# Eight-core trunk step: constant rows repeated between output-projection units, residual turned two groups at a time, vector blocks spread anew

## The chip, the cores and the metric

The kernel runs on the 8 cores of one Trainium2 chip (cores 0 to 3 and 4 to 7 each on a die). No core talks to another; each reads all of the weights. The metric is the device time of the slowest core in microseconds.

## What is computed

Two layers on 128 context tokens and 256 latent tokens of width 2048. Cut to what matters here:

```
for layer in (0, 1):
    shift, scale, gate = split(silu(cond) @ ada_w[layer] + ada_b[layer])     # three vectors of 2048
    h = rms_norm(x, norm_g[layer]) * (1 + scale) + shift
    if layer == 0:                                    # attention
        qa, ka, va, qb, kb, vb, z = split(h @ attn_w_in)
        y = concat(attention_a(qa, ka, va), attention_b(qb, kb, vb)) * silu(z)
        out = y @ attn_w_out                          # "output projection"
    else:                                             # convolution
        a, g, z = split(h @ conv_w_in)
        u = depthwise_conv(a * sigmoid(g)) + dw_b
        y = silu(layer_norm(u, ln_g, ln_b)) * silu(z)
        out = y @ conv_w_out
    x = x + gate * out
result = rms_norm(x, final_g)
```

Everything is float32. Where it is needed a product is made of three fp32r products: high by high, high by low, low by high, with w_hi = w rounded and w_lo = w - w_hi.

## The kernel before

**Data.** Each core owns 128 tokens (`residual`, called x in the code) and streams all weights from HBM in loads of 1 MB. A load of kind "w" is a *unit*: 4 row tiles of 128 by 512 columns of a weight matrix, numbered u = 0 to 131. A load of kind "m" or "a" is a *vector block*: a piece of ada_w, multiplied by the conditioning vector. `PLAN` is a string with one letter for each of the 228 loads, and it is the order of the loads; all of them go through one ring of `RAW` = 8 slots in SBUF (`w_raw`), so load number i can be issued only when load i - 8 has been used.

**The engines.** SyncE issues the loads in order (`feed` in the sync block, L361), each behind a wait that its slot is free. For a unit, ScalarE rounds each half of the load to `w_hi` (L775), VectorE subtracts it into `w_lo` (L1043), and TensorE does 12 matmuls (L508 to L510). The calls `feed(u)` on ScalarE and VectorE mean: split all units below u that aren't split yet. Each engine works through its own list in the order in which the program writes it; `feed` only says how far ahead of the next step the splitting has come. A vector block needs TensorE alone: 4 groups of columns in `vec_acc` (L440); `unit(u)` first does every vector block that PLAN puts ahead of it.

**The place of the change.** Units 52 to 67 are the output projection of layer 0 (U_O = 52), unit 68 is the first of the convolution layer (U_GLU = 68). The heads of the attention run beside units 43 to 60. Around unit 67 stands this sequence:

1. Units 64 to 67 finish the four column groups of the projection. After each, VectorE adds gate times the product to x (`update`, L1245 and L1247, counted by the semaphore `x_done`), and ScalarE squares it for the norm (L937).
2. After the fourth, SyncE, which has waited for `x_done` to be 4, issues two small loads (`in_dw_b`, L398) and only then the load of unit 68 and later ones (L361). What it has issued ahead of that wait are the vector blocks that PLAN puts between units 67 and 68.
3. TensorE does those vector blocks (seven before the change), then repeats four constant rows over the partitions (`repeat_row`, L536: two halves of ln_b, two of final_g, four matmuls each), which ScalarE stores (`store_rows`, L876). Then it turns x (L685: x times the diagonal matrix `rstd_diag`, made by VectorE at L1260), in four groups "x1" of four tiles.
4. For each group VectorE makes h from it (L1264), ScalarE rounds it (`h_hi`, L949), VectorE makes `h_lo` (L1269), and between the first groups the units 68 and 69 are split. In the convolution layer the second half of every unit is multiplied unsplit (L498).

Of the kernel before, what the change touches and what calls it, by code (L numbers as in the profile page):

```python
# [58 lines left out]
U_Z, U_Q, U_O, U_GLU, U_CZ, U_P = (GROUPS * c for c in (C_Z, C_Q, C_O, C_GLU, C_CZ, C_P))  # L59


M_PER = KT // 2
PLAN = "m" * 10 + ("ww" + "m" * 8) * 2 + "ww" + "m" * 6 + "ww" + "aaaa" + "wa" * 12 + "w" * 12 + "wwa" * 4 + "www"
PLAN += "wawaa" * 9 + "waw" + "wwwww" + "a" * 7 + "wwwa" * 9 + "w" * 37
A_SCALE1, A_END = KT, 4 * KT
assert PLAN.count("m") == M_PER * GROUPS and PLAN.count("a") == A_END and PLAN.count("w") == W_UNITS

# [2 lines left out]
REP = 32  # L70
# [8 lines left out]
def blocks_before(u):  # L79

    place = [i for i, kind in enumerate(PLAN) if kind == "w"][u] if u < W_UNITS else len(PLAN)
    return sum(kind != "w" for kind in PLAN[0:place])

# [17 lines left out]
for _k in range(HEADS + 2):  # L101
# [4 lines left out]
    SIDE_USES += [(n, i) for n, i in (("s", _k), ("pt", _k - 1), ("yt", _k - 2), ("o", _k - 1)) if 0 <= i < HEADS]  # L106
    if _k >= HEADS:
        SIDE_USES.append(("ln_g", _k - HEADS))
SIDE_USES += [("shift1", 0)] + [("ln_b", j) for j in range(2)] + [("fin_g", j) for j in range(2)] + [("x1", g) for g in range(4)]


LATE = [(10, "u", 0), (18, "u", 1), (21, "c", 0), (26, "u", 2), (29, "c", 1), (33, "u", 3), (37, "c", 2), (41, "c", 3)]
# [11 lines left out]
def hybrid_trunk(nc, x_seq, cache_k, cache_v, smalls, mods, ada_w, ada_b, weights, rpb_rows,  # L124
                 ln_g, ln_b, dw_b, final_g, y_out, k_new, v_new):
    ctx = ExitStack()
    with ctx:
# [283 lines left out]
        def _(pe):  # L411
            made = [0]

            def fill(name, i):

                n = made[0]
                assert SIDE_USES[n] == (name, i), (SIDE_USES[n], name, i)
                made[0] += 1
                if n >= SIDES:
                    pe.wait_ge(side_free[n % SIDES], n // SIDES)  # L420
                return side[:, n % SIDES]
# [22 lines left out]
            def vectors_to(u):  # L444
                vectors(blocks_before(u))
# [85 lines left out]
            def repeat_row(name, i, j, at=0):  # L531

                bank = fill(name, j)
                for h in range(2):
                    row = ln_rows[at:at + 1, i, h * FOLD + j * N:h * FOLD + (j + 1) * N]
                    end = pe.matmul(bank[h * OUT:(h + 1) * OUT], ones[at:at + 1, 0:OUT], row, start=True, stop=True)  # L536
                end.then_inc(side_ready, 1)
# [111 lines left out]
            for k in range(HEADS + 2):  # L649
# [13 lines left out]
                if k >= HEADS:  # L663

                    pe.wait_ge(lng_in, 16)
                    repeat_row("ln_g", 0, k - HEADS)
            for u in range(FIRST_HEAD + HEADS + 2, U_GLU):
                if u == SHIFT1_AT:
                    columns("shift1", 0, V_SHIFT1, pick_of[:])
                unit(u)  # L670
            vectors_to(U_GLU)

            pe.wait_ge(lnb_in, 16)
            for j in range(2):
                repeat_row("ln_b", 1, j)
            pe.wait_ge(fg_in, 16)
            for j in range(2):
                repeat_row("fin_g", 1, j, REP)

            pe.wait_ge(diag_ready, 4)  # L680
            for g in range(4):
                bank = fill("x1", g)
                for i in range(4):
                    f = 4 * g + i
                    end = pe.matmul(bank[:, i * P:(i + 1) * P], x[:, f * P:(f + 1) * P], diag[:, 0],  # L685
                                    start=True, stop=True)
                end.then_inc(side_ready, 1)
# [70 lines left out]
        def _(act):  # L758
# [23 lines left out]
            def load_root():  # L782

                act.activation(small[:, 40:41], ones[:, 0:1], ACT.Sqrt)
# [88 lines left out]
            def store_rows(name, j, to):  # L873

                bank = wait_side(act, name, j)
                act.activation(to[:, j * N:(j + 1) * N], bank, ACT.Copy).then_inc(free(name, j), 1)  # L876
# [53 lines left out]


            load_root()
            for j in range(4):
                feed(min(U_O + 14 + j, U_GLU))
                act.wait_ge(x_done, j + 1)
                act.drain()
                last = act.activation(tmp[:, 0], x[:, j * N:(j + 1) * N], ACT.Square, accum_out=small[:, 8 + j:9 + j])  # L937
            last.then_inc(sq_done, 1)
            root(1, small[:, 13:14])

            act.wait_ge(v_sent, 16)
            for j in range(2):
                store_rows("ln_b", j, lnb)
            for j in range(2):
                store_rows("fin_g", j, fing)
            act.drain().then_inc(fing_ready, 1)
            for g in range(4):
                act.wait_ge(h1_full, g + 1)
                act.activation(h_hi[:, 4 * g:4 * g + 4], h1[:, 4 * g:4 * g + 4], ACT.Copy).then_inc(h1h_ready, 1)  # L949
# [76 lines left out]
        def _(dve):  # L1026
# [231 lines left out]
            dve.tensor_reduce(small[:, 12:13], small[:, 8:12], mybir.AxisListType.X, ALU.add)  # L1258
            rstd(1, small[:, 12:13], small[:, 13:14])
            dve.tensor_scalar(diag[:, 0], ident, small[:, 13:14], None, ALU.mult).then_inc(diag_ready, 1)  # L1260
            for g in range(4):
                bank = wait_side(dve, "x1", g)
                for f in range(4 * g, 4 * g + 4):
                    last = dve.tensor_scalar(h1[:, f], bank[:, f % 4 * P:(f % 4 + 1) * P], gain[:, 1, f:f + 1],  # L1264
                                             shift[:, 1, f:f + 1], ALU.mult, ALU.add)
                last.then_inc(free("x1", g), 1)
                dve.drain().then_inc(h1_full, 1)
                dve.wait_ge(h1h_ready, g + 1)
                dve.tensor_tensor(h_lo[:, 4 * g:4 * g + 4], h1[:, 4 * g:4 * g + 4],  # L1269
                                  h_hi[:, 4 * g:4 * g + 4].bitcast(F32), ALU.subtract).then_inc(h1_ready, 1)  # L1270
                if g < 2:
                    feed(U_GLU + g + 1)

            def glu(j):

# [231 lines left out]
```

## Time and profile before

| | us |
|---|---|
| median of 3 runs | 751.08 (750.9 to 752.98) |
| the profiled execution | 754.16 |
| its span on the slowest core (core 3) | 752.4 |
| spans of the 8 cores | 745.5 to 752.4 |
| busy on core 3: TensorE / VectorE / ScalarE | 642.4 / 360.7 / 272.6 |
| moved by DMA | 246.07 MB, mean 327 GB/s |

The profile is of one execution, on its slowest core. Its span runs from the first to the last instruction; the execution's time is 1.8 us longer than that span. A row of the timeline gives the start, the length, the engine, the line and what is written and read, with the idle time ahead of it in brackets and what ended it. A row of a window gives the length of the window, the busy time of each engine, the clock granted to TensorE (1.00 is 2.4 GHz, 0.50 is 1.2 GHz), the busy share of the DMA engines and GB/s.

### The profile page before, as it was taken

What the parts mean: (1) busy time and instruction counts of PE and PEld (TensorE: products, weight loads), DVE (VectorE), ACT (ScalarE), POOL (GpSimd) and SP (SyncE); (2) the same over time, 40 slices, a digit from 0 to 9 for tenths busy, and PEclk for the clock granted to TensorE, in tenths of its full rate; (3) what the DMA queues carried; (4) which work ended last, traced back from release to release, by engine and by line L of the source; (5) the groups of instructions that cost most, each with busy time, mean ns of one, the idle gap of its engine ahead of it and who ended that gap; (6) DMA issues with size and microseconds to landing.
All of it is one profiled execution on the core that took longest, in us unless ns stands there. A gap on an engine that the chain in (4) does not pass through costs nothing.

```text
span 752.4 us, 8386 instructions; the slowest of 8 cores (745.5 to 752.4 us)
## 1 busy us (share of the span) xinstructions
PE 642.4 (85%) x3234; PEld 397.8 (53%) x3234; DVE 360.7 (48%) x518; ACT 272.6 (36%) x415; POOL 14.5 (2%) x24
## 2 busy tenths in 40 slices
PE   2888787699999997878889999977799998898865
PEld 0454435376676784555555565634355554465433
DVE  1031422434233785576455454752627887984102
ACT  3450302344342864544535434532432323212101
POOL 0001101100000000000000000000000000000001
PEclk9999587799999999989988999997899999999999
DMA  9999999999999999999999999999799999999995
GB/s 268 340 335 334 338 338 339 336 334 339 330 337 338 325 316 337 336 332 335 326 336 311 328 333 345 334 338 341 261 319 335 338 337 342 333 338 338 337 335 190
DMA packets 34785, 246.07 MB, mean 327 GB/s; under 512 B 3949, under 2 KB 3981, under 8 KB 5303
## 3 DMA queue, kind: packets, MB, share of 16 engines
q1 hardware_dynamic: 34410, 244.95, 97.4%
q8 instruction: 26, 0.43, 0.2%
q10 hardware_dynamic: 336, 0.59, 0.2%
q14 instruction: 13, 0.11, 0.1%
HBM read 244.41 MB, written 0.85 MB: 326 GB/s over the span
## 4 chain that ended last, share of the span: by engine, by line
PE 47%; DMA 34%; DVE 11%; ACT 3%; DVEq 2%; ACTq 2%; issue 1%; SPq 0%
DMA w_raw<-in_weights 25%; PE acc L508 9%; PE acc L510 8%; PE acc L509 8%; PE vec_acc L440 6%; DMA w_raw<-in_mods 5%; DVE work L1295 4%; DVE conv_t L1297 3%; PE acc L498 3%; DVE w_lo L1043 3%; PE acc L491 2%; DMA w_raw<-in_ada_w 2%; DMA params_and_consts<-in_smalls 2%; PE side L558 2%; ACT w_hi L775 2%; ACTq L891 2%
## 5 line engine op out<-in xcount | busy, mean ns | idle before, releaser
L1043 DVE TENSOR_TENSOR w_lo<-w_raw,w_hi 128x1024 fp32r<-128x1024 f32 x168 | 198.7, 1225 | 126.1 <-ACT w_hi L775 122.6
L775 ACT ACTIVATE w_hi<-w_raw 128x1024 fp32r<-128x1024 f32 x168 | 169.7, 1052 | 204.5 <-DMA w_raw<-in_weights 193.5
L440 PE MATMUL vec_acc<-w_raw,cond_cols 128*32 128x512 f32 x768 | 101.3, 628 | 14.9 <-DMA w_raw<-in_mods 7.2
L508 PE MATMUL acc<-w_hi,h_hi 128*128 128x512 f32 x192 | 87.8, 457 | 22.5 <-DVE w_lo L1043 21.1
L508 PE MATMUL acc<-w_hi,seq_hi 128*128 128x512 f32 x160 | 67.8, 424 | 15.5 <-DVE w_lo L1043 15.5
L510 PE MATMUL acc<-w_hi,h_lo 128*128 128x512 f32 x192 | 77.8, 405 | 0.0
L509 PE MATMUL acc<-w_lo,h_hi 128*128 128x512 f32 x192 | 77.7, 405 | 0.0
L508 PEld LDWEIGHTS acc<-w_hi,h_hi 128*128 128x128 f32 x192 | 37.4, 195 | 59.9 <-DVE w_lo L1043 30.0
L509 PE MATMUL acc<-w_lo,seq_hi 128*128 128x512 f32 x160 | 65.7, 411 | 0.0
L510 PE MATMUL acc<-w_hi,seq_lo 128*128 128x512 f32 x160 | 65.5, 409 | 0.0
L498 PE MATMUL acc<-w_raw,h 128*128 128x512 f32 x128 | 61.8, 606 | 0.0
L508 PEld LDWEIGHTS acc<-w_hi,seq_hi 128*128 128x128 f32 x160 | 31.8, 198 | 37.1 <-DVE w_lo L1043 23.3
L440 PEld LDWEIGHTS vec_acc<-w_raw,cond_cols 128*32 128x32 f32 x768 | 18.3, 110 | 61.7 <-issue 35.1
L491 PE MATMUL acc<-w_raw,y_t 128*64 128x256 f32 x256 | 31.2, 385 | 13.8 <-DMA w_raw<-in_weights 11.7
L509 PEld LDWEIGHTS acc<-w_lo,h_hi 128*128 128x128 f32 x192 | 37.7, 196 | 8.8 <-issue 2.9
L510 PEld LDWEIGHTS acc<-w_hi,h_lo 128*128 128x128 f32 x192 | 37.6, 196 | 8.8
L1295 DVE TENSOR_TENSOR work<-u_t,params_and_consts 128x1984 f32<-128x1984 f32 x16 | 35.6, 2225 | 7.0 <-ACTq L959 5.8
L1061 DVE COPY vector_rows<-vec_acc 128x512 f32<-128x512 f32 x6 | 4.1, 690 | 69.6 <-PE vec_acc L440 69.4
L1297 DVE TENSOR_REDUCE conv_t<-work 128x64 f32<-128x1984 f32 x16 | 35.5, 2220 | 1.2
L510 PEld LDWEIGHTS acc<-w_hi,seq_lo 128*128 128x128 f32 x160 | 31.6, 198 | 7.8
L509 PEld LDWEIGHTS acc<-w_lo,seq_hi 128*128 128x128 f32 x160 | 31.8, 199 | 7.0
L498 PEld LDWEIGHTS acc<-w_raw,h 128*128 128x128 f32 x128 | 24.7, 193 | 18.7 <-issue 15.9
(174 smaller groups left out, 622.3 us busy)
## 6 DMA issues: line engine op xcount, KB each, us to landing
w_raw<-in_weights SPq DMA_DIRECT2D x131, 1024.0 KB, 15.0
w_raw<-in_ada_w SPq DMA_DIRECT2D x64, 1024.0 KB, 14.1
w_raw<-in_mods SPq DMA_DIRECT2D x32, 1024.0 KB, 21.9
x_seq<-in_x_seq SPq DMA_DIRECT2D x2, 1024.0 KB, 8.3
params_and_consts<-in_smalls SPq DMA_DIRECT2D x1, 1208.0 KB, 13.1
w_raw<-in_weights SPq DMA_DIRECT2D x4, 256.0 KB, 20.8
cache_k_rows<-in_cache_k SPq DMA_DIRECT2D x1, 640.0 KB, 15.3
v<-in_cache_v SPq DMA_DIRECT2D x1, 640.0 KB, 15.6
```

The source lines that it names most:

```text
L440: end = pe.matmul(vec_acc[REP * j:REP * (j + 1)], cs_cols[:, t], raw[:, i % RAW, j * N:(j + 1) * N], start=(b == start), stop=(b == vector ...
L491: end = pe.matmul(acc_of(c)[0][rows, col:col + N // 2], tokens, half_of(raw, W_LOADS[u], n)[:, piece], start=(kt == 0), stop=(kt == KT - 1))
L498: end = pe.matmul(out, h1[:, kt], half_of(raw, W_LOADS[u], n)[:, cols], start=(kt == 0), stop=(kt == KT - 1))
L508: pe.matmul(out, xh, wh, start=(kt == 0), stop=False)
L509: pe.matmul(out, xh, wl, start=False, stop=False)
L510: end = pe.matmul(out, xl, wh, start=False, stop=(kt == KT - 1))
L558: end = pe.matmul(bank[:, t * P:(t + 1) * P], rows[:, f * P:(f + 1) * P], diag[:, t], start=True, stop=True)
L775: act.activation(w_hi[:, hi_slot(n)], half_of(raw, i, n), ACT.Copy).then_inc(hi_ready, 1)
L891: act.drain().then_inc(pt_ready, 1)
L1043: dve.tensor_tensor(half_of(w_lo, i, n), half_of(raw, i, n), w_hi[:, hi_slot(n)].bitcast(F32), ALU.subtract).then_inc(lo_ready, 1)
L1295: dve.tensor_tensor(products, moved, taps.unsqueeze(1).broadcast_to([P, OUT, TAPS]), ALU.mult)
L1297: dve.tensor_reduce(convT[:, f], products, mybir.AxisListType.X, ALU.add)
```

## The change

Three things are altered, and PLAN with them:

- The four `repeat_row` steps move from behind unit 67 to the places ahead of units 62, 63, 64 and 65 (`ROWS_AT`). ScalarE's `store_rows` move with them: ahead of each stands `feed(u)`, that is, the split of all units below that u.
- TensorE turns groups 0 and 1 of x when two of the vector blocks behind unit 67 are done, then does one block, then turns groups 2 and 3, then does two more.
- VectorE makes h of groups 0 and 1 first and then alternates: `h_lo` of a group, the split of a unit, h of the group after next.
- PLAN: behind unit 67 stand five vector blocks and not seven; of the two, each follows two units further on. Four blocks move from between units 44 and 51 (attention heads) to between units 8 and 19. The number of loads ahead of unit 62 and ahead of unit 68's own five or seven blocks is the same.

```diff
-PLAN = "m" * 10 + ("ww" + "m" * 8) * 2 + "ww" + "m" * 6 + "ww" + "aaaa" + "wa" * 12 + "w" * 12 + "wwa" * 4 + "www"
-PLAN += "wawaa" * 9 + "waw" + "wwwww" + "a" * 7 + "wwwa" * 9 + "w" * 37
+PLAN = "m" * 10 + ("ww" + "m" * 8) * 2 + "ww" + "m" * 6 + "ww" + "aaaa" + "wawawaa" * 4 + "w" * 12 + "wwa" * 4 + "www"
+PLAN += "wawa" * 4 + "wawaa" * 5 + "waw" + "wwwww" + "a" * 5 + "wwa" * 2 + "wwwa" * 9 + "w" * 33
...
-SIDE_USES += [("shift1", 0)] + [("ln_b", j) for j in range(2)] + [("fin_g", j) for j in range(2)] + [("x1", g) for g in range(4)]
+ROWS_AT = {U_O + 10: ("ln_b", 0), U_O + 11: ("ln_b", 1), U_O + 12: ("fin_g", 0), U_O + 13: ("fin_g", 1)}
+SIDE_USES += list(ROWS_AT.values()) + [("shift1", 0)] + [("x1", g) for g in range(4)]
...
             for u in range(FIRST_HEAD + HEADS + 2, U_GLU):
+                if u in ROWS_AT:
+                    name, j = ROWS_AT[u]
+                    if j == 0:
+                        pe.wait_ge(lnb_in if name == "ln_b" else fg_in, 16)
+                    repeat_row(name, 1, j, 0 if name == "ln_b" else REP)
                 if u == SHIFT1_AT:
                     columns("shift1", 0, V_SHIFT1, pick_of[:])
                 unit(u)
-            vectors_to(U_GLU)
-
-            pe.wait_ge(lnb_in, 16)
-            for j in range(2):
-                repeat_row("ln_b", 1, j)
-            pe.wait_ge(fg_in, 16)
-            for j in range(2):
-                repeat_row("fin_g", 1, j, REP)
-
+
+            vectors(blocks_before(U_GLU) - 3)
             pe.wait_ge(diag_ready, 4)
             for g in range(4):
+                if g == 2:
+                    vectors(blocks_before(U_GLU) - 2)
                 bank = fill("x1", g)
...
             load_root()
+            act.wait_ge(v_sent, 16)
+            for u, (name, j) in ROWS_AT.items():
+                feed(u)
+                store_rows(name, j, lnb if name == "ln_b" else fing)
+            act.drain().then_inc(fing_ready, 1)
             for j in range(4):
                 feed(min(U_O + 14 + j, U_GLU))
                 act.wait_ge(x_done, j + 1)
...
-            act.wait_ge(v_sent, 16)
-            for j in range(2):
-                store_rows("ln_b", j, lnb)
-            for j in range(2):
-                store_rows("fin_g", j, fing)
-            act.drain().then_inc(fing_ready, 1)
...
-            for g in range(4):
+            def modulate(g):
+
                 bank = wait_side(dve, "x1", g)
                 for f in range(4 * g, 4 * g + 4):
                     last = dve.tensor_scalar(h1[:, f], bank[:, f % 4 * P:(f % 4 + 1) * P], gain[:, 1, f:f + 1],
                                              shift[:, 1, f:f + 1], ALU.mult, ALU.add)
                 last.then_inc(free("x1", g), 1)
                 dve.drain().then_inc(h1_full, 1)
+
+            def low_h1(g):
+
                 dve.wait_ge(h1h_ready, g + 1)
                 dve.tensor_tensor(h_lo[:, 4 * g:4 * g + 4], h1[:, 4 * g:4 * g + 4],
                                   h_hi[:, 4 * g:4 * g + 4].bitcast(F32), ALU.subtract).then_inc(h1_ready, 1)
+
+            modulate(0)
+            modulate(1)
+            for g in range(4):
+                low_h1(g)
                 if g < 2:
                     feed(U_GLU + g + 1)
+                    modulate(g + 2)
```

ScalarE before, between the last head and the first square: each pair of `w_hi` rows is the split of one unit, here 62, 63, 64, 65 and, behind the first square, 66.

```order
L784 ACTIVATE small<-ones 128x1
L775 ACTIVATE w_hi<-w_raw 128x1024 [waits w_used,raw_in6] x2
L775 ACTIVATE w_hi<-w_raw 128x1024 [waits w_used,raw_in7] x2
L775 ACTIVATE w_hi<-w_raw 128x1024 [waits w_used,raw_in0] x2
L775 ACTIVATE w_hi<-w_raw 128x1024 [waits w_used,raw_in1] x2
L937 ACTIVATE tmp,small<-residual 128x512 [waits x_updated]
L775 ACTIVATE w_hi<-w_raw 128x1024 [waits w_used,raw_in2] x2
```

ScalarE now, the same place:

```order
L785 ACTIVATE small<-ones 128x1
L877 ACTIVATE ln_b<-side 128x512 [waits side_ready,v_sent]
L776 ACTIVATE w_hi<-w_raw 128x1024 [waits w_used,raw_in6] x2
L877 ACTIVATE ln_b<-side 128x512 [waits side_ready]
L776 ACTIVATE w_hi<-w_raw 128x1024 [waits w_used,raw_in7] x2
L877 ACTIVATE final_g<-side 128x512 [waits side_ready]
L776 ACTIVATE w_hi<-w_raw 128x1024 [waits w_used,raw_in0] x2
L877 ACTIVATE final_g<-side 128x512 [waits side_ready]
L776 ACTIVATE w_hi<-w_raw 128x1024 [waits w_used,raw_in1] x2
```

Each store of a repeated row stands ahead of the split of the unit that follows it.

TensorE now, at the border of units 61 and 62 (the last matmuls of 61, the repeated row, a vector block, the first matmuls of 62):

```order
L509 MATMUL acc<-w_hi,y_hi 128x512 [waits y_ready]
L510 MATMUL acc<-w_lo,y_hi 128x512
L511 MATMUL acc<-w_hi,y_lo 128x512
L537 MATMUL side<-ln_rows,ones 64x512 [waits side_free2,ln_b_in]
L537 MATMUL side<-ln_rows,ones 64x512
L441 MATMUL vec_acc<-w_raw,cond_cols 32x512 [waits raw_in5]
L441 MATMUL vec_acc<-w_raw,cond_cols 32x512 x3
L509 MATMUL acc<-w_hi,y_hi 128x512 [waits y_ready,w_lo_ready]
```

The repeated row comes behind the whole of unit 61. Before, no L536 row stood here.

SyncE now, from the load of unit 67 on: the vector blocks behind it, the two small loads, then units 68 and 69.

```order
L362 DMA w_raw<-in_weights 128x2048 [waits vec_used] x2
L362 DMA w_raw<-in_ada_w 128x2048 [waits w_used]
L362 DMA w_raw<-in_ada_w 128x2048 [waits vec_used]
L362 DMA w_raw<-in_ada_w 128x2048 [waits w_used] x3
L399 DMA gate<-in_dw_b 1x1024 [waits x_updated]
L362 DMA w_raw<-in_weights 128x2048 [waits w_used] x2
```

Before, the third of the `in_ada_w` rows counted x5. The wait for `x_updated` stands where it stood, five loads behind unit 67 and not seven.

## Rows read from the trace of the kernel before

**Rows 1.** Page, second part: GB/s in 40 slices of the span.
```profile
GB/s 268 340 335 334 338 338 339 336 334 339 330 337 338 325 316 337 336 332 335 326 336 311 328 333 345 334 338 341 261 319 335 338 337 342 333 338 338 337 335 190
```

**Rows 2.** Windows of core 3 about the place of the change (columns as told above).
```profile
498.00:500.00 2.00, 1.96 (x5) 1.57 (x6) 1.90 (x3) 0.00 (x0) 0.00 (x0) 0.51 1.00 348
...
540.00:542.00 2.00, 2.00 (x4) 0.53 (x2) 0.00 (x0) 0.31 (x1) 0.00 (x0) 0.50 0.37 147
542.00:544.00 2.00, 2.00 (x11) 0.61 (x11) 1.22 (x1) 0.75 (x1) 0.00 (x0) 0.90 0.10 41
544.00:546.00 2.00, 2.00 (x9) 1.30 (x8) 0.78 (x2) 1.06 (x1) 0.00 (x0) 1.00 0.47 119
```

**Rows 3.** Spans and clocks of two cores.
```profile
core 2: 751.6 us, clock 0.937
core 3: 752.4 us, clock 0.940
```

**Rows 4.** A window of core 2.
```profile
540.00:550.00 10.00, 10.00 (x36) 5.17 (x35) 3.50 (x3) 3.18 (x3) 0.00 (x0) 0.94 0.96 338
```

**Rows 5.** Timeline of core 3, SyncE's issues.
```profile
475.73 20.11 SPq L361 DMA_DIRECT2D w_raw<-in_ada_w  x7
504.21 0.24 SPq L398 DMA_DIRECT2D gate<-in_dw_b  x1
...
504.88 1.54 SPq L361 DMA_DIRECT2D w_raw<-in_weights  x3
...
528.60 14.33 SPq L361 DMA_DIRECT2D w_raw<-in_weights  x3
```

**Rows 6.** Timeline of core 3, ScalarE.
```profile
464.96 0.60 ACT L876 ACTIVATE ln_g<-side 128x512 f32<-128x512 f32 x1 [3.12 <-PE side L536]
...
474.92 2.00 ACT L775 ACTIVATE w_hi<-w_raw 128x1024 fp32r<-128x1024 f32 x2 [2.06 <-DMA w_raw<-in_weights]
...
490.12 1.99 ACT L775 ACTIVATE w_hi<-w_raw 128x1024 fp32r<-128x1024 f32 x2
```

**Rows 7.** Timeline of core 3, TensorE, units 60 to 67 and what follows.
```profile
463.84 1.07 PE L536 MATMUL side<-ln_rows,ones 1*64 1x512 f32 x4
...
475.63 1.07 PE L440 MATMUL vec_acc<-w_raw,cond_cols 128*32 128x512 f32 x8
477.30 0.50 PE L508 MATMUL acc<-w_hi,y_hi 128*128 128x512 f32 x1 [0.60 <-DVE w_lo L1043]
...
487.26 0.49 PE L508 MATMUL acc<-w_hi,y_hi 128*128 128x512 f32 x1
...
492.47 0.50 PE L508 MATMUL acc<-w_hi,y_hi 128*128 128x512 f32 x1 [2.18 <-DVE w_lo L1043]
...
495.09 0.39 PE L510 MATMUL acc<-w_hi,y_lo 128*128 128x512 f32 x1
498.04 0.80 PE L508 MATMUL acc<-w_hi,y_hi 128*128 128x512 f32 x1 [2.56 <-DVE w_lo L1043]
...
502.56 4.50 PE L440 MATMUL vec_acc<-w_raw,cond_cols 128*32 128x512 f32 x40
508.77 1.07 PE L440 MATMUL vec_acc<-w_raw,cond_cols 128*32 128x512 f32 x8 [1.71 <-DMA w_raw<-in_ada_w]
...
514.10 4.70 PE L536 MATMUL side<-ln_rows,ones 1*64 1x512 f32 x16
518.73 5.34 PE L685 MATMUL side<-rstd_diag,residual 128*128 128x128 f32 x32
```

**Rows 8.** Timeline of core 3, VectorE.
```profile
503.46 0.69 DVE L1247 TENSOR_TENSOR residual<-residual,tmp 128x512 f32<-128x512 f32 x1
...
520.85 1.37 DVE L1264 TENSOR_SCALAR h<-side,gain,shift 128x128 f32<-128x128 f32 x4 [14.63 <-PE side L685]
```

**Rows 9.** Windows of core 0 (early units) and of core 1 (heads).
```profile
160.00:170.00 10.00, 10.00 (x64) 6.00 (x62) 7.68 (x22) 6.04 (x12) 0.00 (x0) 1.00 0.94 306
...
350.00:360.00 10.00, 9.75 (x49) 6.24 (x49) 8.48 (x29) 3.86 (x8) 0.00 (x0) 0.89 0.85 261
```

## The prediction, made before the changed kernel was run

> **What bounds the kernel now.** I read the GB/s line first. Nearly every slice moves 325 to 345 GB/s, and the slice near 535 us only 261 [rows 1]. At about 338 GB/s a 1 MB load takes 3.1 us. The kernel is bound by its stream of loads; time is lost where the DMA engines stand idle, and whatever an engine does beside a running stream costs nothing. So the question for each part of the change is whether it makes the stream run dry.
>
> Then the windows around the low slice: core 3's DMA share is 0.37, 0.10 and 0.47 in three windows of 2 us, which is 1.26 + 1.80 + 1.06 = 4.1 us idle [rows 2]. The slowest-of-eight number doesn't hang on core 3 alone: core 2 has a span of 751.6 us against 752.4 [rows 3], and in the 10 us where core 3 stalls it is idle for 0.4 us only [rows 4]. If this stall vanished everywhere, core 2 would still need 751.2 us.
>
> Why it stalls, from the timelines. x_done reached 4 when the last update ended at 504.15 [rows 8], and SyncE went on to unit 68's load 0.7 us later, at 504.88 [rows 5]. The seven blocks behind unit 67 had been issued by then, from 475.73 on, one whenever a unit was used [rows 5]. TensorE took those blocks and, from 514.10, the four repeated rows in 4.7 us; the turning of x began only at 518.73 [rows 7], though the diagonal matrix was there at 506.2: VectorE waited 14.63 us for it [rows 8]. So the blocks and rows did stand ahead of the chain to h. The late chain freed slots late (three issues spread over 14.3 us [rows 5]), hence 4.1 us without a transfer.
>
> **What the change gives.** Taking the rows away (4.7 us) and five of seven blocks from in front of the turning lets it start right after the diagonal, and h of two groups at once puts ScalarE's rounding behind VectorE's work. At the very most this gives back the idle time: 4.1 us on core 3, 0.4 us on core 2.
>
> **What it costs: the rows in their new place.** ScalarE's store of a row waits for TensorE's row, which stands behind all of unit u-1, and the split of unit u stands behind that store. Up to now units 62 to 65 were split as soon as they landed: the split of 62 began at 474.92 and ended a wait for its load [rows 6]. The row of unit 62 can't be made before unit 61 is done, 475.63 [rows 7], and from there each unit is one closed circle through three engines:
>
> - the row on TensorE to the start of the store on ScalarE: 463.84 to 464.96, 1.12 us [rows 6, 7]
> - the store: 0.60 us [rows 6]
> - start of the split to the first matmul of the unit: 490.12 to 492.47, 2.35 us [rows 6, 7]
> - the unit's matmuls: 492.47 to 495.09 and one more of about 0.25, 2.9 us [rows 7]
>
> That is 6.95 us for a unit where a load lands every 3.1 us. Unit 62 starts at 475.63 + 1.12 + 0.60 + 2.35 = 479.7 instead of 477.30, unit 65 three circles later at 500.5 instead of 487.26 [rows 7]. For units 66 and 67 the circle is that of before, through the update and the square: 5.2 us (487.26 to 492.47) and 5.6 us (to 498.04) [rows 7]. Unit 67 starts at 511.3 and ends at 514.2. From there to x_done = 4 is 1.6 us as before (502.56 to 504.15) [rows 7, 8], so 515.8, and unit 68's load is issued at 516.5.
>
> **What that does to the stream.** With one load in flight behind another every 3.1 us from the landing of unit 62 at 474.92, loads go on landing up to the last vector block ahead of SyncE's wait. The sixth block behind unit 67 is 11 loads on, 509.0 by this count; TensorE took it at 508.77 [rows 7], so the count holds. Now only five blocks stand ahead of the wait; the fifth is 10 loads on, 505.9. Their slots are free in time: the fifth needs unit 64 used, now at about 496.5, more than the 5 us ahead that it takes. After 505.9 nothing is in flight until SyncE passes the wait at 516.5. The stream restarts some 2 us after the issue: in the stall of before, the load issued when unit 70 was done (the last of the three, about 542.6 [rows 5]) shows as bandwidth only from about 545 [rows 2]. I take 2.2 us: 518.7. Idle: 518.7 - 505.9 = 12.8 us.
>
> Here the Trainium skill has a smaller figure: "DMA: Bandwidth & Descriptors", section "Latency and other measured facts", gives about 0.6 us to the first byte for a load issued by SyncE. By it the idle time would be 1.6 us shorter; the row's 2.2 us holds the landing of the first packets, and I stay with the row.
>
> **The clock.** After two waits of 2.18 and 2.56 us between units the granted clock was 0.51 and unit 67's matmuls took 4.5 instead of 2.9 us, that is, at 1.2 instead of 2.4 GHz [rows 2, 7]. Six such waits now follow each other, each some 3 us. From below no unit more is slow than before (one, already in the x_done = 504.15 of before, but not in my 2.9 us: +1.6). From above all six are, with their rows: 6 x 1.6 + 4 x 1 = about 13 us. I take two to three: +4 us. Idle then is 16.8 us, bounds 12.8 and 26.
>
> **The rest.** After the restart every load lands at 3.1 us; the chain to h from 520 on (some 15 us to unit 70 in the old order of VectorE, 520.85 [rows 8] to 536, and no longer in the new) runs beside it and costs nothing: unit 70's load lands 13 us after the restart. The earlier vector blocks: 160 to 170 us core 0 loses 0.6 us, 350 to 360 us core 1 loses 1.5 us [rows 9]. Four more blocks there make the first looser (gain 0 to 0.6) and give TensorE less block work but also less transfer time per head (between -1 and +2.5). I count both at nothing; what hides them is a queue of three or more loads in flight. Data moved, start and tail don't change.
>
> **Sum.** Each core loses its old idle time and gets 16.8 us. Core 3: 752.4 - 4.1 + 16.8 = 765.1. Core 2: 751.6 - 0.4 + 16.8 = 768.0, the slowest, 15.6 above 752.4. The profiled execution took 754.16 us, 3.1 above the median 751.08. The difference goes onto the median: 766.7; as the cores' order changes from run to run and a core with little old idle time isn't always the slowest, I say **766**.
>
> **Rivals.**
>
> - *All cold.* Each circle leaves TensorE waiting about 3 us, and every unit from 62 to 67 runs at 1.2 GHz: idle 26 us, 775. For it: unit 67 ran at 0.51 behind such a wait [rows 2]. Against: the unit behind the 2.18 us wait still ran fast [rows 7]. The Trainium skill's "TensorE: Matmul & The Clock Gate", section "HAM oscillation — how this bites in real kernels", tells of a kernel whose every batch starts cold behind a wait for data; by that rule it would be this case.
> - *Half a circle.* The row's store and matmul overlap more than I think, or slots give some slack, so a circle is 4.5 us: x_done = 4 at about 506 to 508, idle 4 to 6 us: 755.
> - *The stream never dries* and the change does what its parts say: rows fit the 2 us waits between units 65 to 67, turning starts at 506.2, no stall at 540. Core 3 gives back 4.1, core 2 0.4: between 747 and 750.5, 749. It decides if a circle stays under about 3.8 us. For it: TensorE has idle time there. The Trainium skill's "Perfetto Trace Analysis", section "Optimization Strategy", advises to interleave stretches with different bounds, and would expect this one. Against: ScalarE's list puts the split behind the store, and 2.35 + 2.9 us alone is over 3.8.
> - *No difference.* The old stall goes and one of the same size comes: 751.
>
> **How the numbers follow.** Forecast 0.71, its own range 761 to 771 (clock +0 to +9, heads -1 to +2.5). All cold 0.08, half a circle 0.10, the stream never dries 0.07, no difference 0.04. The range 757 to 773 leaves out the faster and unchanged cases, most of the cold one and half of the half circle: about 0.2. A measurement tells 0.3%, 2.3 us, from no change: faster 0.07, same 0.04, slower 0.89.
>
> **What would show it.** Right: ScalarE's stores of ln_b and final_g (L877) ahead of four splits at 6.5 to 9 us apart; TensorE's units 62 to 65 as far apart, with waits of about 3 us for w_lo; SyncE waiting about 15 us at L399; a hole in the DMA share of 12 us or more near 506 to 520 on every core, and none near 540; the turning of x starting right behind the diagonal, about 518 to 524, no earlier than before. Wrong: units 62 to 65 still 3 to 4 us apart, or SyncE's issue of unit 68's load before 510.

## The result and the profile after

The changed kernel is slower. The ratio to the kernel before is **1.0253, 95% interval 1.0178 to 1.0328**, some 19 us; that it is slower by more than 2% is not certain. Its median is 769.97 us (766.95 to 775.31; over all six executions it is 773.56), beside 751.88 us for the kernel before in the same comparison. The profiled execution took 768.12 us. In some executions the cores of one die show a lower granted clock and the time is some per cent longer, so medians and ratios below leave such executions out, and where cores 0 to 3 were slowed in all of them (series C) only cores 4 to 7 are compared.

The page of the changed kernel, the span and the GB/s line:

```profile
span 766.3 us, 8386 instructions; the slowest of 8 cores (756.0 to 766.3 us)
...
GB/s 257 346 346 345 337 334 343 343 310 343 315 332 319 343 324 335 346 343 334 334 343 346 339 341 339 296 55 225 348 330 343 348 340 333 337 326 346 342 343 195
```

Before there was one slice at 261 [rows 1]. The slice near 540 us is back at 330, and three slices at 296, 55 and 225 stand between 479 and 536 us: 19 us to a slice, so more than one slice's worth of transfers is missing. Over 480 to 570 us the DMA engines are idle for 22.0, 23.7, 24.9, 22.7, 23.9, 21.6, 23.2 and 22.1 us on cores 0 to 7, 23.0 on the mean, summed over windows of 2 us; before they were idle for 2.2 on the mean. All cores have the hole, so it goes straight into the time.

Spans and granted clocks:

```profile
core 3: 756.0 us, clock 0.943
...
core 6: 766.3 us, clock 0.877
core 7: 765.7 us, clock 0.882
```

**The circle.** ScalarE of core 6, the slowest; the bracket is the idle time ahead of the row and what ended it:

```profile
472.31 0.60 ACT L877 ACTIVATE ln_b<-side 128x512 f32<-128x512 f32 x1 [3.75 <-PE side L537]
472.80 1.99 ACT L776 ACTIVATE w_hi<-w_raw 128x1024 fp32r<-128x1024 f32 x2
482.00 0.60 ACT L877 ACTIVATE ln_b<-side 128x512 f32<-128x512 f32 x1 [7.21 <-PE side L537]
482.49 1.99 ACT L776 ACTIVATE w_hi<-w_raw 128x1024 fp32r<-128x1024 f32 x2
490.40 0.60 ACT L877 ACTIVATE final_g<-side 128x512 f32<-128x512 f32 x1 [5.91 <-PE side L537]
```

Before, the idle time ahead of a split was ended by the load [rows 6]. Now TensorE's row ends it: ScalarE stands for 5.9 to 7.2 us with landed weights behind it in its own list. TensorE on the same core:

```profile
471.13 1.07 PE L537 MATMUL side<-ln_rows,ones 1*64 1x512 f32 x4
...
475.16 0.80 PE L509 MATMUL acc<-w_hi,y_hi 128*128 128x512 f32 x1 [1.97 <-DVE w_lo L1043]
475.75 0.63 PE L510 MATMUL acc<-w_lo,y_hi 128*128 128x512 f32 x1
...
480.58 1.37 PE L537 MATMUL side<-ln_rows,ones 1*64 1x512 f32 x4
484.85 0.80 PE L509 MATMUL acc<-w_hi,y_hi 128*128 128x512 f32 x1 [2.90 <-DVE w_lo L1043]
...
489.27 1.07 PE L537 MATMUL side<-ln_rows,ones 1*64 1x512 f32 x4
493.25 0.80 PE L509 MATMUL acc<-w_hi,y_hi 128*128 128x512 f32 x1 [2.90 <-DVE w_lo L1043]
...
498.51 1.07 PE L537 MATMUL side<-ln_rows,ones 1*64 1x512 f32 x4
...
502.77 0.79 PE L509 MATMUL acc<-w_hi,y_hi 128*128 128x512 f32 x1 [2.19 <-DVE w_lo L1043]
...
508.43 0.53 PE L509 MATMUL acc<-w_hi,y_hi 128*128 128x512 f32 x1 [0.17 <-DVE w_lo L1043]
...
514.00 0.50 PE L509 MATMUL acc<-w_hi,y_hi 128*128 128x512 f32 x1 [2.54 <-DVE w_lo L1043]
```

The circle can be read off link by link. From the row at 471.13 to the start of the store 1.18 us, to the split 0.49, to the unit's first matmul 2.36 (475.16), to the next row 5.42 (480.58): 9.45 us. The next two circles take 8.69 and 9.24. The first three links are close to what the prediction took (1.12, 0.60 and 2.35); only the matmuls are longer, 0.63 us each where rows of before have 0.39 [rows 7]. Units 62, 63, 64 and 65 start 9.7, 8.4 and 9.5 us apart.

**The wait.** SyncE of core 6, and the data share after it:

```profile
471.23 27.72 SPq L362 DMA_DIRECT2D w_raw<-in_ada_w  x5
519.98 0.24 SPq L399 DMA_DIRECT2D gate<-in_dw_b  x1
...
520.56 0.83 SPq L362 DMA_DIRECT2D w_raw<-in_weights  x2
```

Five blocks are issued up to 498.95, and then nothing for 21 us, until x_done stands at 4. Unit 67's last update ends at 519.92:

```profile
519.23 0.69 DVE L1247 TENSOR_TENSOR residual<-residual,tmp 128x512 f32<-128x512 f32 x1
...
521.71 0.29 DVE L1260 TENSOR_SCALAR rstd_diag<-params_and_consts,small 128x128 f32<-128x128 f32 x1
```

Windows of core 6; the last three columns are TensorE's granted clock, DMA share and GB/s:

```profile
492.00:494.00 2.00, 0.75 (x2) 0.66 (x3) 2.00 (x2) 0.88 (x1) 0.00 (x0) 0.50 0.97 340
494.00:496.00 2.00, 2.00 (x7) 1.54 (x6) 0.33 (x1) 0.00 (x0) 0.00 (x0) 0.50 0.63 246
496.00:498.00 2.00, 2.00 (x6) 1.63 (x5) 0.00 (x0) 0.00 (x0) 0.00 (x0) 0.50 0.09 37
498.00:500.00 2.00, 2.00 (x11) 0.69 (x10) 0.00 (x0) 0.36 (x1) 0.00 (x0) 0.93 0.32 49
500.00:502.00 2.00, 0.57 (x6) 0.49 (x5) 0.51 (x1) 1.83 (x3) 0.00 (x0) 0.92 0.85 340
502.00:504.00 2.00, 1.23 (x3) 1.04 (x4) 2.00 (x4) 0.40 (x1) 0.00 (x0) 0.50 0.32 135
504.00:506.00 2.00, 2.00 (x6) 1.52 (x6) 1.22 (x2) 0.55 (x2) 0.00 (x0) 0.50 0.00 0
...
520.00:522.00 2.00, 0.44 (x8) 0.00 (x0) 0.77 (x4) 0.93 (x3) 0.00 (x0) 1.00 0.20 29
522.00:524.00 2.00, 1.95 (x16) 1.86 (x16) 0.76 (x3) 0.00 (x0) 0.00 (x0) 1.00 0.91 274
```

There are two holes. The main one goes from about 502.6 (a share of 0.32 in the window from 502) to 521.6: 19.0 us. Ahead of it lies another of 0.74 + 1.82 + 1.36 = 3.9 us between 494 and 500, when SyncE still had a block to issue but its slot, unit 64's, was not used before 498.5. The clock column shows why the circles grew: 0.50 from 492 to 498 and again from 502 to 506, the lower level of 1.2 GHz.

TensorE turns x at 522.05, right behind the diagonal. It now starts 2.1 us behind x_done = 4 (519.92) and not 14.6 us behind it, as before (504.15 to 518.73) [rows 7, 8]. But x_done itself came so much later that the turning, the part of the change that looks largest, stands no earlier than it did.

### The profile page after: what moved, and what is told of

It is laid out like the page before. It is cut to its first block, busy times and chain, and to the rows that moved or that the text cites. A ratio compares the mean times of both kernels' runs of the same rounds, so it can differ in the third digit from the quotient of the medians.

```text
span 766.3 us, 8386 instructions; the slowest of 8 cores (756.0 to 766.3 us)
## 1 busy us (share of the span) xinstructions
PE 677.4 (88%) x3234; PEld 419.6 (55%) x3234; DVE 360.9 (47%) x518; ACT 273.0 (36%) x415; POOL 14.6 (2%) x24
## 4 chain that ended last, share of the span: by engine, by line
PE 66%; DMA 21%; DVE 7%; ACT 3%; issue 1%; DVEq 1%; ACTq 0%; SPq 0%
DMA w_raw<-in_weights 15%; PE acc L509 12%; PE acc L510 11%; PE acc L511 11%; PE vec_acc L441 8%; PE acc L492 7%; PE acc L499 6%; DMA w_raw<-in_mods 4%; DVE w_lo L1043 3%; DMA params_and_consts<-in_smalls 2%; ACT w_hi L776 2%; PE side L559 2%; PE side L640 1%; PE side L547 1%; DVE work L1305 1%
## 5 line engine op out<-in xcount | busy, mean ns | idle before, releaser
L441 PE MATMUL vec_acc<-w_raw,cond_cols 128*32 128x512 f32 x768 | 106.6, 657 | 7.0 <-DMA w_raw<-in_mods 3.6
L509 PE MATMUL acc<-w_hi,seq_hi 128*128 128x512 f32 x160 | 71.5, 447 | 14.2 <-DVE w_lo L1043 14.2
L510 PE MATMUL acc<-w_lo,seq_hi 128*128 128x512 f32 x160 | 69.4, 434 | 0.0
L499 PE MATMUL acc<-w_raw,h 128*128 128x512 f32 x128 | 69.2, 669 | 0.0
L511 PE MATMUL acc<-w_hi,seq_lo 128*128 128x512 f32 x160 | 69.1, 432 | 0.0
L509 PEld LDWEIGHTS acc<-w_hi,seq_hi 128*128 128x128 f32 x160 | 34.6, 216 | 37.0 <-DVE w_lo L1043 21.7
L509 PE MATMUL acc<-w_hi,y_hi 128*128 128x512 f32 x64 | 31.8, 497 | 12.7 <-DVE w_lo L1043 12.7
L511 PEld LDWEIGHTS acc<-w_hi,seq_lo 128*128 128x128 f32 x160 | 34.6, 216 | 7.7
L510 PEld LDWEIGHTS acc<-w_lo,seq_hi 128*128 128x128 f32 x160 | 34.8, 217 | 6.8
L492 PE MATMUL acc<-w_raw,y_t 128*64 128x256 f32 x256 | 34.1, 423 | 3.9 <-DMA w_raw<-in_weights 3.9
```

What stands on the lines that cost most here:

```text
L441: end = pe.matmul(vec_acc[REP * j:REP * (j + 1)], cs_cols[:, t], raw[:, i % RAW, j * N:(j + 1) * N], start=(b == start), stop=(b == vector ...
L492: end = pe.matmul(acc_of(c)[0][rows, col:col + N // 2], tokens, half_of(raw, W_LOADS[u], n)[:, piece], start=(kt == 0), stop=(kt == KT - 1))
L499: end = pe.matmul(out, h1[:, kt], half_of(raw, W_LOADS[u], n)[:, cols], start=(kt == 0), stop=(kt == KT - 1))
L509: pe.matmul(out, xh, wh, start=(kt == 0), stop=False)
L510: pe.matmul(out, xh, wl, start=False, stop=False)
L511: end = pe.matmul(out, xl, wh, start=False, stop=(kt == KT - 1))
```

## The experiments

There are three series, A, B and C. In each the kernel before was timed beside the others on the same chip, 752.23 us in A and 750.36 us in B; A and C were run on a chip with one and the same number, B on another. The idle time is the sum over 480 to 570 us, the mean of the eight cores. A ratio is not the quotient of the two medians beside it.

| label | series | median us | ratio, 95% interval | idle us |
|---|---|---|---|---|
| e1_rows_back | A | 746.77 | 0.9927, 0.9909 to 0.9946 | 2.5 |
| e3_split_ahead | A | 748.96 | 0.9953, 0.9936 to 0.997 | 4.6 |
| e2_rows_only | A | 764.92 | 1.0169, 1.0147 to 1.0192 | 16.6 |
| e4_loads_ahead | A | 759.50 | 1.0092, 1.0075 to 1.011 | 13.5 |
| e7_pairs_only | B | 748.92 | 0.9998, 0.9951 to 1.0045 | 0.2 or less |
| e8_old_spread | B | 753.08 | 1.0039, 0.9994 to 1.0083 | 3.0 |
| e6_back_ahead | B | 745.68 | 0.9963, 0.9918 to 1.0009 | 0.5 or less |
| e5_both | B | 743.41 | 0.9922, 0.9882 to 0.9962 | 0.3 or less |

Series C has no such ratio. Its numbers are spans: the median of cores 4 to 7 in each execution, and of those the median over 8 to 11 executions (one execution of e9, of 3409 us, is left out). The idle time here is that of cores 4 to 7 in the profiled execution.

| label | span of cores 4 to 7, us | idle us |
|---|---|---|
| kernel before | 744.9 | not profiled |
| e9_spread_only | 744.6 | 2.3 |
| e10_changed_again | 764.2 | 22.7 |
| e11_back_again | 744.5 | 2.7 |
| e12_both_again | 743.3 | 0.2 or less |

### Is it the rows' place, and is it the split behind them?

e1_rows_back is the changed kernel with only the rows and their stores back where they stood: TensorE makes them behind unit 67 and two vector blocks, ScalarE stores them once the root is loaded.

```diff
                 if u in ROWS_AT:
-                    name, j = ROWS_AT[u]
-                    if j == 0:
-                        pe.wait_ge(lnb_in if name == "ln_b" else fg_in, 16)
-                    repeat_row(name, 1, j, 0 if name == "ln_b" else REP)
...
             vectors(blocks_before(U_GLU) - 3)
+            for name, j in ROWS_AT.values():
+                if j == 0:
+                    pe.wait_ge(lnb_in if name == "ln_b" else fg_in, 16)
+                repeat_row(name, 1, j, 0 if name == "ln_b" else REP)
```

> The changed kernel with the four repeated rows put back behind unit 67 (made after two of the five vector blocks, stored after the last square); turning in two parts, h of two groups at once and PLAN stay as changed. Theory A (the rows' new place costs: ScalarE's store stands ahead of the split of the next unit, so each of units 62 to 65 is one closed circle of about 7 us or more, and SyncE's wait for x_done then holds the stream): units 62 to 65 start 3 to 4 us apart again, SyncE waits under 10 us for x_done, the hole in the stream near 500 shrinks from some 20 us to 1 to 3 us; time 748 to 754, within 0.4% of before. Theory B (five blocks and not seven behind unit 67 leave SyncE too few loads ahead of its wait, or the new order of VectorE costs): the hole stays over 8 us and the time over 758.

Measured: 746.77 us, 0.9927, just under the range expected. The loss is gone, and the rest of the change is left as a gain of 5.5 us. Units 62 to 65 start at 467.77, 472.19, 475.66 and 479.08 on core 5. SyncE there:

```profile
470.81 11.66 SPq L362 DMA_DIRECT2D w_raw<-in_ada_w  x5
499.86 0.24 SPq L399 DMA_DIRECT2D gate<-in_dw_b  x1
```

The five blocks take 11.66 us to issue and not 27.72. The wait at L399 is still there, from 482.5 to 499.86, 17.4 us where under 10 were expected, but most of it lies beside loads that were queued ahead of it; 0.8 to 5.2 us of idle time are left on seven cores. So the wait by itself costs little; it needs a chain that is late.

e2_rows_only goes the other way: the kernel before with nothing but the rows moved.

```diff
+ROWS_AT = {U_O + 10: ("ln_b", 0), U_O + 11: ("ln_b", 1), U_O + 12: ("fin_g", 0), U_O + 13: ("fin_g", 1)}
...
+            for u, (name, j) in ROWS_AT.items():
+                feed(u)
+                store_rows(name, j, lnb if name == "ln_b" else fing)
```

> The kernel before with the four repeated rows alone moved between units 61 and 65, as the change does; seven blocks behind unit 67, turning and h as before. Theory A: units 62 to 65 start 7 to 9 us apart, SyncE waits as long for x_done, but two more loads (6.2 us) stand ahead of its wait, so the hole is some 6 us shorter than the changed kernel's: 10 to 15 us; time 758 to 764. Theory B: time within 0.5% of before, hole under 3 us.

Measured: 764.92 us, 1.0169, +12.7 us, with a hole of 16.6 us; both lie just above what was expected. SyncE of core 0:

```profile
475.45 39.63 SPq L362 DMA_DIRECT2D w_raw<-in_ada_w  x7
523.43 0.24 SPq L399 DMA_DIRECT2D gate<-in_dw_b  x1
```

The seven blocks now take 39.63 us to issue (20.11 before [rows 5]). The hole is 6.4 us shorter than in the changed kernel, because two more loads of 3.1 us stand ahead of the wait. So the rows' place alone makes the loss, and moving two blocks behind the wait makes the hole longer.

e3_split_ahead leaves the rows where the change put them and lets ScalarE look further ahead: it splits units u and u + 1 before it stores the row that stands ahead of unit u.

```diff
             for u, (name, j) in ROWS_AT.items():
-                feed(u)
+                feed(u + 2)
```

> The changed kernel with ScalarE's feed(u) ahead of each row's store replaced by feed(u + 2): units u and u + 1 are split before it waits for the row. Rows, turning, h and PLAN stay as changed. Theory A: the circle opens; units 62 to 65 start about 4 us apart (2.9 us of matmuls and 1.1 us of row, while a load lands every 3.1 us), x_done reaches 4 some 2 to 4 us later than before, hole 2 to 5 us; time 750 to 755. Theory B: hole over 8 us, time over 758. A theory that the rows cost by TensorE's time alone (4 x 1.1 us): the spacing in the changed kernel would be 4 us too and this edit would gain nothing.

Measured: 748.96 us, 0.9953, a little under the 750 to 755 expected. TensorE of core 1:

```profile
470.59 1.07 PE L537 MATMUL side<-ln_rows,ones 1*64 1x512 f32 x4
472.59 0.50 PE L509 MATMUL acc<-w_hi,y_hi 128*128 128x512 f32 x1
...
475.56 1.07 PE L537 MATMUL side<-ln_rows,ones 1*64 1x512 f32 x4
476.56 0.50 PE L509 MATMUL acc<-w_hi,y_hi 128*128 128x512 f32 x1
...
479.50 1.07 PE L537 MATMUL side<-ln_rows,ones 1*64 1x512 f32 x4
```

A unit with its row takes 4 us, and up to unit 66 TensorE doesn't wait for w_lo. The rows are in the same places as in the slow kernel; only ScalarE's list is another. That is the circle, shown by opening it. The rows between units buy nothing either: e3 is 2.2 us slower than e1, and has 2.1 us more idle time.

### What SyncE's wait adds

e4_loads_ahead keeps the circle and lets SyncE issue the loads of units 68 and 69, and the block behind them, ahead of its wait for x_done.

```diff
-            feed(U_GLU)
+            feed(U_GLU + 2)
             sp.wait_ge(x_done, 4)
```

> The changed kernel with SyncE issuing units 68 and 69 and the block behind them ahead of its wait for x_done (feed(U_GLU + 2) in place of feed(U_GLU)), so that only used slots hold the stream. The circles of units 62 to 65 stay (7 to 9 us apart). Theory A with its second half (the wait for x_done holds the stream): the one long hole becomes two or three short ones between 506 and 522, together 5 to 10 us; time 758 to 763, 8 to 12 us faster than the changed kernel. If the slots alone held the stream, it would be unchanged, about 770.

Measured: 759.50 us, 1.0092, in the range; but 13.5 us stay idle where 5 to 10 were expected. Three loads of 3.1 us stand ahead of the wait and 9.5 us of the hole went with them. The rest isn't the wait. SyncE of core 0, and its windows from 504 to 510:

```profile
473.67 26.42 SPq L362 DMA_DIRECT2D w_raw<-in_ada_w  x5
509.43 3.56 SPq L362 DMA_DIRECT2D w_raw<-in_weights  x2
519.59 0.33 SPq L362 DMA_DIRECT2D w_raw<-in_ada_w  x1
521.14 0.24 SPq L399 DMA_DIRECT2D gate<-in_dw_b  x1
```

```profile
504.00:506.00 2.00, 2.00 (x5) 1.61 (x6) 1.90 (x4) 0.00 (x0) 0.00 (x0) 0.50 0.00 0
...
508.00:510.00 2.00, 1.82 (x6) 0.96 (x5) 1.70 (x2) 1.21 (x2) 0.00 (x0) 0.59 0.00 0
```

Unit 68's load goes out at 509.43, when a slot is free, and not at the wait's 521.14. The DMA share from 504 to 510 is 0.00 all the same: **the slots** are held by units that the circle makes late. The hole is therefore one loss with two doors; opening one leaves the other.

### What the rest of the change is worth

e7_pairs_only is the kernel before with VectorE's new order alone (h of groups 0 and 1 first, then h_lo).

```diff
-            for g in range(4):
+            def modulate(g):
...
+            modulate(0)
+            modulate(1)
+            for g in range(4):
+                low_h1(g)
                 if g < 2:
                     feed(U_GLU + g + 1)
+                    modulate(g + 2)
```

> The kernel before with the change to VectorE's order alone: h of groups 0 and 1 first, then the alternation. PLAN, rows and turning as before. Theory P: the chain to unit 70 is some 3 us shorter, the stall near 540 goes from 0.3 to 4.4 us to under 2 us on each core; time 0 to 2 us below before, 750 to 752. Theory Q would have 747 to 749 here.

Measured: 748.92 us, 0.9998 (0.9951 to 1.0045). The old stall is gone, on all cores (0.2 us idle or less). A window of the profiled core where core 3 had shares of 0.37, 0.10 and 0.47 before [rows 2]:

```profile
535.00:550.00 15.00, 15.00 (x58) 7.77 (x56) 3.69 (x4) 4.26 (x5) 0.00 (x0) 1.00 0.99 335
```

And yet no gain can be told. This fits the prediction's reading of core 2, but the interval would hide a gain of 3.7 us, so it doesn't show it. It takes only VectorE's pairs to end this stall, not the turning ahead of the blocks.

e8_old_spread is e1_rows_back with the old places of the four early vector blocks; e9_spread_only is the kernel before with their new ones, the same edit the other way round.

```diff
-"aaaa" + "wawawaa" * 4 + "w" * 12 ... "wawa" * 4 + "wawaa" * 5 + "waw"
+"aaaa" + "wa" * 12 + "w" * 12 ... "wawaa" * 9 + "waw"
```

> The kernel of e1_rows_back (rows behind unit 67) with the four vector blocks put back from between units 8 and 19 to between units 44 and 51, as PLAN had them before. Theory P (the spread is what made e1 and e3 faster than before: the traces show the second ln_g row 3 to 5 us earlier than in e2_rows_only, which has the old PLAN, and this before any other edit can act): time 749.5 to 752, 3 to 5 us above e1_rows_back, and the second ln_g row back at about 469 us. Theory Q (the gain comes from the earlier turning and from h of two groups at once, the spread counts for nothing as predicted): time as e1_rows_back, 746 to 748.

> The kernel before with nothing but the four vector blocks moved in PLAN from between units 44 and 51 to between units 8 and 19. Theory P (this spread is what makes e1_rows_back faster than before): 747 to 749 where before is 752, ratio 0.993 to 0.996. Theory Q (it counts for nothing, as predicted): ratio 0.998 to 1.002.

Measured: e8 753.08 us, 1.0039 (0.9994 to 1.0083), above what either theory had, and the second ln_g row stands at 464.4 us on core 3 and not back at 469. In the same series e6_back_ahead, with the new spread, has a ratio lower by 0.0076, 5.7 us, of which some 2.7 us are its missing idle time; the two intervals overlap. e9 is 744.6 us beside 744.9 us for the kernel before on cores 4 to 7, which is nothing.

What the spread does can be seen further ahead, at units 15 to 30. Core 0 of e2_rows_only (old spread) and of e4_loads_ahead (new spread), both series A:

```profile
210.00:270.00 60.00, 59.93 (x264) 43.02 (x263) 29.10 (x26) 28.00 (x31) 0.00 (x0) 0.93 0.93 300
...
210.00:270.00 60.00, 60.00 (x279) 41.08 (x279) 25.11 (x22) 24.89 (x28) 0.00 (x0) 0.90 0.99 338
```

TensorE is busy throughout in both, and its granted clock is near 0.9. With the old spread the transfers fall back to 300 GB/s. Over this window the DMA engines of e2 are idle for 2.5 to 4.2 us on cores 0 to 5, and for 0.2 us on cores 6 and 7, whose clock stood at 1.00 up to 240. In e1, e3 and e4 it is 0.1 to 0.2 us on the mean of all cores. In series B every core's clock stood at 1.00 here, and e8 and e6 are idle for 0.3 and 0.1 us. So the new spread saves some 2.4 us of transfers where the clock stands near 0.9, and next to nothing where it stands at 1.00: a likely reason is that a vector block asks TensorE for about 1 us and a unit for 2.9 [rows 7], so that more blocks among these units give TensorE less to do for each load. That is a part of e1's gain at most. The kernel before was not profiled in series A, and where the rest of the 5.5 us comes from stays open.

### Closing both doors

e5_both is the changed kernel with e3's edit and e4's; e6_back_ahead is e1_rows_back with e4's.

```diff
-                feed(u)
+                feed(u + 2)
...
-            feed(U_GLU)
+            feed(U_GLU + 2)
             sp.wait_ge(x_done, 4)
```

> The changed kernel with both mends: ScalarE splits units u and u + 1 ahead of each row's store, and SyncE issues units 68 and 69 and the block behind them ahead of its wait for x_done. The hole of 2.5 to 6 us that e3_split_ahead has left near 496 to 502 closes to 0 to 2 us; time 2 to 5 us below e3_split_ahead: 744 to 747. If that hole costs nothing (given back later), 749.

> The kernel of e1_rows_back (rows behind unit 67) with SyncE issuing units 68 and 69 and the block behind them ahead of its wait for x_done. The hole of 0.2 to 5 us near 496 to 502 closes; time 1 to 4 us below e1_rows_back: 743 to 746. If that hole costs nothing, 747.

Measured: e5 743.41 us, 0.9922 (0.9882 to 0.9962), e6 745.68 us, 0.9963 (0.9918 to 1.0009). In both the stream never stops between 480 and 570 us, as expected. The page of e5 (span 740.6 us), to be held against the lines of before and after:

```profile
GB/s 259 344 341 343 344 327 343 344 337 339 334 340 338 339 306 344 341 342 346 338 328 343 326 334 323 343 348 341 338 338 349 344 345 324 346 341 342 345 326 175
```

The intervals of e5 and e6 overlap and don't rank them. Series C repeats the main comparisons.

> The changed kernel itself, once more, on one chip with the versions that mend it. Prediction: its own 1.020 by the text's sum (766 over 751). If the first measurement's 1.025 is the kernel's and not the chip's, 1.023 to 1.027 again, and the hole of 22 to 25 us on every core with it.

> The kernel of e1_rows_back once more, to stand beside e9_spread_only on one chip. Theory P: within 0.2% of e9_spread_only. Theory Q: 0.5% or more below it. Ratio to before 0.991 to 0.995 if the first measurement holds.

> The kernel of e5_both (rows between the units, split ahead, loads ahead) once more beside e11_back_again. In its first profile it had no hole left on any core, e1_rows_back 0.2 to 5.2 us. If the hole counts, this one is 0.2 to 0.5% below e11_back_again: ratio to before 0.988 to 0.992; if not, the two are alike.

These are the changed kernel, e1_rows_back and e5_both again. On cores 4 to 7 the changed kernel has 764.2 us beside 744.9 us before, again 19 us more, with the same hole. With the rows back (e11) it is 744.5 us, as e9 with its 744.6; with both mends (e12) 743.3 us. So taking the rows out of the circle gives 20 us, and closing what is left of the hole about 1 us, a little less than the 0.2% expected at least. Against the kernel before, e5 gains 0.8% in series B with its interval, but only 1.6 us (0.2%) on cores 4 to 7 of series C: that it is faster at all is likely, how much is not settled.

## Why the prediction was right, and where it missed

**The circle, the wait, the place: right.** Stores ahead of four splits, units 62 to 65 held by them, SyncE waiting at L399 behind five blocks, one long hole on every core, the earliest from 496 and the latest up to 522, and none near 540, the turning right behind the diagonal and no earlier: each is in the rows above, and e1, e2 and e3 show the cause from three sides. The sign rested on this. The size was too small: the ratio on 751.08 gives 770.1 where 766 stood, still inside the range. The loss is 19 us where 15.6 were worked out. The hole was missed by more: 22.9 us on core 6, worked out below, where 16.8 stood. That the time stayed in the range all the same is in part luck: 2.2 us of old idle time went on the mean of the cores, where the sum took off 0.4, and some 2 us more came back at a place that is not shown.

**The matmuls of a circle: mis-sized.** The sum had 2.9 us for each and +4 us for the clock in all. Counted from the row of unit 62 to x_done = 4, the forecast with its +4 is 44.2 us (475.63 to 519.8), and core 6 took 48.8 (471.13 to 519.92). Four units, not two or three, ran at 1.2 GHz for most of their matmuls, at 5.3 to 5.4 us and 4.4 for unit 63; unit 66 ran at 2.4 GHz and unit 67 half of each. So the clock cost 5.42 + 4.42 + 5.26 + 5.3 - 4 x 2.9 = 8.8 us and not 4, which is all of the 4.6 us by which x_done came later. The rival that had every unit cold had the better reading of the row at 0.51 [rows 2], and its hole of 26 us was nearer to the 22.9. The rule that the Trainium skill tells in "TensorE: Matmul & The Clock Gate", section "HAM oscillation — how this bites in real kernels", that each batch behind a wait starts cold, agrees for four of the six units; units 66 and 67 started at 2.4 GHz, unit 67 behind a wait of 2.54 us. I had weighed one cold unit against one warm one behind equal waits, and that was too little to take the low side.

**"Their slots are free in time": wrong.** Unit 64 was used at 498.5 and the fifth block went out only then. That made a hole of its own of 3.9 us on core 6, and e4 shows that slots alone hold 13.5 us once the wait is out of the way. The count held unit 64's use at 496.5 against the landing of the fifth block alone, and not against the stream, which wants a free slot every 3.1 us while circles free one every 9.

**The restart: a little too dear.** From the start of the issue of unit 68's load at 520.56 the stream is back at 521.6, 1.0 us later where 2.2 stood:

```profile
521.40:521.60 0.20, 0.00 (x0) 0.00 (x0) 0.14 (x1) 0.02 (x1) 0.00 (x0) 1.00 0.00 0
521.60:521.80 0.20, 0.00 (x0) 0.00 (x0) 0.12 (x2) 0.00 (x0) 0.00 (x0) 1.00 1.57 165
```

The row at 520.56 issues two loads in 0.83 us, so the first was out at about 520.98, and its first transfers start 0.6 us after that. The 0.6 us to the first byte of the Trainium skill's "DMA: Bandwidth & Descriptors", section "Latency and other measured facts", agrees when it is counted from there, and was nearer than my row.

Together, for core 6: 16.8 + 4.6 for the later x_done - 1.2 for the restart - 1.2 for the fifth block, which landed later = 19.0, and 3.9 for the slots, is 22.9 us.

**The rest counted at nothing.** The old stall counted for nothing, and e7 does not contradict it. The spread counted for nothing too, between 0 and 0.6 us of gain and -1 to +2.5 at the heads. Cores 4 to 7 of series C agree (0.3 us); where the clock stood near 0.9 in units 15 to 30 it saved some 2.4 us, which the sum, read from a row at 1.00 [rows 9], could not have. In the profile of the changed kernel the clock stood at 1.00 there on most cores, so the sum is 23.0 - 2.2 = 20.8 us against the measured 19, inside the interval of 13.4 to 24.7.

**The rival "the stream never dries", 749 us,** describes what came once the circle was opened: e3 749.0, e1 746.8 us. The Trainium skill's "Perfetto Trace Analysis", section "Optimization Strategy", says that interleaving stretches with different bounds may help. Here no run shows a gain from it: with the circle open the rows between the units are 2.2 us slower than the rows behind (e3 and e1).

## What to carry to other kernels

When work is moved between two units of a pipeline, look at every engine that it touches for what stands behind it in that engine's own order: a store that waits for another engine, ahead of the next unit's first step, closes a circle, and the pipeline runs at the sum of its parts. The remedy is to issue the later units' first step ahead of the store. When a stream is at stake, count both how many loads stand ahead of a queue's wait and how often a slot comes free, and expect the lower clock for most matmuls that stand behind repeated waits, as in four of the six units here.

## What the hardware showed unasked

The granted clock stood near 0.81 for long stretches on some cores: on cores 6 and 7 of the changed kernel (0.81 from 150 to 210 us, while cores 4 and 5 had 1.00) and on cores 0 to 3 of every profile of series C. Core 3 of three kernels of series C, first e9_spread_only:

```profile
620.00:680.00 60.00, 60.00 (x229) 33.23 (x229) 45.50 (x28) 12.52 (x19) 0.00 (x0) 0.82 0.88 297
```

then e10_changed_again and e11_back_again:

```profile
620.00:680.00 60.00, 60.00 (x201) 32.66 (x200) 46.91 (x28) 16.82 (x22) 0.00 (x0) 0.84 1.00 338
...
620.00:680.00 60.00, 59.39 (x252) 33.30 (x252) 43.23 (x25) 10.95 (x17) 0.00 (x0) 0.82 1.00 335
```

TensorE is busy for 59.4 us or more of 60 in all three. In e9 the DMA share falls to 0.88, 7.2 us idle in 60, and in the two others it doesn't. The hole of over 20 us ahead of this window is not what keeps the share up: e10 has that hole and e11 doesn't. These are single traces; what makes the difference stays open.
